# Three of eight query-weight chunks loaded into other buffers, at an earlier point of the program

## The chip, the cores and the metric

The kernel runs on all 8 cores of one Trainium2 chip. Every core executes the same program on its own inputs; there is no exchange between cores. The time is the device time of the slowest core, in microseconds (us), as a median over several runs.

## What is computed

Two layers of a decoder, for a prompt of 512 tokens and a sample group of 8 sequences with 8 new tokens each. Layer 0 is a convolution mixer, layer 1 forgetting attention with 12 heads; each has a cross-attention to 256 memory tokens beside it and is followed by a gated FFN. The change lies in layer 1, where values, queries and keys are projected from the normed tokens:

```python
hp = rmsnorm(xp, norm1[i]); hs = rmsnorm(xs, norm1[i])
zp = hp @ fox_w_in[j]
zs = hs @ fox_w_in[j]
qp, kp, vp, lfp = fox_heads(zp, fox_b_f[j], fox_q_norm[j], fox_k_norm[j])
qs, ks_, vs, lfs = fox_heads(zs, fox_b_f[j], fox_q_norm[j], fox_k_norm[j])
mix_p = fox_prompt(qp, kp, vp, lfp).reshape(xp.shape[0], xp.shape[1], FOX_W)
mix_s = fox_sample(qs, ks_, vs, lfs, cache_fox_k[j], cache_fox_v[j], cache_fox_logf[j],
                   page_table).reshape(xs.shape[0], xs.shape[1], FOX_W)
```

## The kernel before

Every core computes keys and values of the whole prompt and of one sample sequence (520 tokens), but queries only for its own 64 prompt tokens and its 8 sample tokens (72 tokens).

**Weights come in chunks**, numbered in the order of their use: 98 to 105 are the value weights (`C_V`, 390 KB each), 106 to 113 the query weights (`C_Q`, 512 KB each), 114 to 119 the key weights (`C_K`), 120 to 127 the output projection (`C_WO1`), and from 128 (`C_GU1`) the second FFN. Matmuls take fp32 values as a high and a low part. So each chunk passes four stations: SP issues its load into a buffer; ACT copies it into `wH` (`hi_to`, L1008); DVE subtracts that from the raw chunk and writes `wL` (`lo_to`, L442, which counts `lo_done`); PE multiplies three times, high by high, low by high and high by low, and counts `w_used`. `wH` and `wL` have three buffers each, so ACT may start on chunk c when PE has used chunk c-3. Every engine meets the chunks in order, and between them has other work at places fixed in the code.

**Buffers of the loads.** Chunks up to 126 go round four buffers, `raw`: chunk c lies in `raw[c % 4]`, and SP waits for `lo_done` of chunk c-4 before it issues the load of c. From chunk 127 on (`C_LATE`) nine further buffers, `raw_late`, join the ring; they lie on memory that earlier stages no longer need, three of them on the values' tile `vtok` and three behind it. `loaded_at` gives buffer, semaphore and use count of a chunk; `load_to` on SP issues the loads in order of the chunk numbers, each with its wait.

**The stages around the change**, in PE's order: the last FFN chunks of layer 0 (up to 97); the values (L1688: 8 chunks, first columns 0 to 389, then the rest); the queries (`moving`, L1428: 72 tokens, 6 matmuls per chunk); the keys (`product`, L1416, 48 pairs of matmuls per chunk), each with a normalisation by DVE (L729 is its reciprocal); then scores and attention. Beside them, ACT loads the constants `cst` on its own queue when the values begin (L1215), uses them in `selR` (L1224) and takes the square roots of the token norms (L1226 to L1231) around the high parts of chunks 102 and 103, both ahead of the values' second half; it copies the finished values to `vtok` (L1238, L1240) between query chunks, and a half of the queries to `qtok` (L1254) after them. POOL gathers 16 pages of cached keys into `page` (L2085), one as each value chunk and each of the first five query chunks begins, the last three after all queries.

Of the kernel before, what the change touches and what calls it, by code (L numbers as in the profile page):

```python
# [75 lines left out]
C_V = C_DN0 + len(DN_KS) * KD  # L76
C_Q = C_V + 8
# [5 lines left out]
RAW, SLOTS_W = 4, 3  # L83
RAW_LATE, EARLY = 9, 3
RING_LATE = RAW_LATE + RAW
C_LATE = C_GU1 - 1
SCORE_ORDER = (2, 3, 0, 1)
FREE_PAGES = 13
NC_LO = 32


# [69 lines left out]
def build(nc):  # L161
# [3 lines left out]
    def chunk_size(n):  # L165
        if C_DN0 <= n < C_V:
            return P * DN_KS[(n - C_DN0) % len(DN_KS)]
        return 2 * VH if C_V <= n < C_Q else CHUNK

    def chunk(n):  # L170

        if C_DN0 <= n < C_V:
            j, part = divmod(n - C_DN0, len(DN_KS))
            k0 = sum(DN_KS[:part])
            return dram["w_dn0"][j, :, k0 * P:(k0 + DN_KS[part]) * P]
        first = {"w_conv0": C_QM, "w_mem0": C_MEM[0], "w_conv1": C_CONV[1], "w_mem1": C_MEM[1],
                 "w_out0": C_WO0, "w_gu0": C_GU0, "w_v": C_V, "w_q": C_Q, "w_k": C_K,
                 "w_out1": C_WO1, "w_gu1": C_GU1, "w_dn1": C_DN1}
        name = max((c, name) for name, c in first.items() if c <= n)[1]
        return dram[name][n - first[name]]  # L180

    with ExitStack() as ctx:
# [25 lines left out]
        def at(name, shape, offset, dt=F32):  # L208
            size = 4
            for n in shape[1:]:  # L210
                size *= n
            end = offset + size + (-size) % 32
            assert end <= nc.sbuf_usable_end, (name, end)
            return nc.alloc_sbuf_tensor_at(name, shape, dt, offset=offset), end
# [9 lines left out]
        aL_at = top[0]  # L224
        aL = sb("aL", [P, KD, T], F32R)
        raw_at = top[0]
        raw = sb("raw", [P, RAW, CHUNK])
# [4 lines left out]
        tmp_at = top[0]  # L232
        tmp = sb("tmp", [P, 2, T])
        rb_at = top[0]
# [7 lines left out]
        BASE = top[0]  # L242
# [14 lines left out]
        u_all, o = at("u_all", [P, KC, UROW], BASE)  # L257
        u_sample = u_all[:, :, SAMPLE0:UROW]
        yc, o = at("yc", [P, KC, T], o)
        diag, o = at("diag", [P, STEPS, SHIFTS, LANES], o)  # L260
# [5 lines left out]
        prob0, o = at("prob0", [P, 2, 2, NM], o)  # L266
        pT0, o = at("pT0", [P, 2, 4, P], o)
        kmT[0], o = at("kmT0", [P, MP, 2, NM], o)
        kvt[0], o = at("kvt0", [P, MT, 2 * MW], o)
        qm, o = at("qm", [P, MP, T], o)  # L270
        ksT[0], o = at("ksT0", [P, MP, NM], o)
        vs[0], o = at("vs0", [P, MT, MW], o)
        cst0, o = at("cst0", [P, N_CONST0], o)
# [5 lines left out]
        mixH, o = at("mixH", [P, KD, T], o, F32R)  # L279
        r0, o = at("r0", [P, T], o)  # L280
        assert o <= keep_at
        mixL, o = at("mixL", [P, KD, T], shifted_at, F32R)
# [5 lines left out]
        memT, o = at("memT", [P, KD, NM], mixH_at)  # L288
        mL[1], o = at("mL1", [P, KD, NM], mixH_at, F32R)
        mH[1], o = at("mH1", [P, KD, NM], o, F32R)  # L290
        msq, o = at("msq", [P, KD, NM], prob_at)


        gH, o = at("gH", [P, KF, T], BASE, F32R)
        gL, o = at("gL", [P, KF, T], o, F32R)
        xo_at = o
        xo, o = at("xo", [P, KD, TQ], o)
# [3 lines left out]
        lfp, o = at("lfp", [P, NP, NH], o)  # L301
        assert o <= keep_at, o - keep_at


        vtok, o = at("vtok", [P, NT, CH], BASE)
        kT, o = at("kT", [P, HP, T], o)
        page_at = o
        page, o = at("page", [P, NP, CH], o)
        cst, o = at("cst", [P, N_CONST1], o)
        lfs, o = at("lfs", [P, NP, NH], o)  # L310
        selR, o = at("selR", [DH, HP * P], o, F32R)
        assert o <= xo_at, o - xo_at

        xg, o = at("xg", [P, KD, TQ], page_at + 4 * CH * FREE_PAGES)
        aoH, o = at("aoH", [P, KD, TQ], o, F32R)
        aoL, o = at("aoL", [P, KD, TQ], o, F32R)
        assert o <= page_at + 4 * CH * NP

        S, o = at("S", [ROWS, NPAST + NQ], xT_at)
        rn, o = at("rn", [P, T], o)  # L320
        oL, o = at("oL", [P, KD, TQ], o, F32R)
        ncR, o = at("ncR", [DH, SEQ], o, F32R)
        work, o = at("work", [P, 4, NT * NH], o)
        assert o <= aH_at, o - aH_at
        qtok, o = at("qtok", [TQ, D], xT_at)
        qsq, o = at("qsq", [TQ, D], o)
# [5 lines left out]
        lfx, o = at("lfx", [P, NP, ROWS], aH_at)  # L332
        oH, oH_end = at("oH", [P, KD, TQ], o, F32R)
        assert oH_end <= aL_at
        probs, o = at("probs", [P, 2, SEQ], aL_at)
        pT, o = at("pT", [P, 2, TT, P], o)
        pTs, o = at("pTs", [P, NP + 1, ROWS], o)
        os_, o = at("os_", [ROWS, 4 * DH], o)
        assert o <= raw_at
        xtok, o = at("xtok", [TQ, D], sq_at)  # L340
        qT, o = at("qT", [P, UNITS, TQ], qT_at)

        raw_late, homes = [], {0: (oH_end, aL_at), EARLY - 1: (tmp_at, rb_at), EARLY: (BASE, page_at)}
        for s in range(RAW_LATE):
            if s in homes:
                o, limit = homes[s]
            slot, o = at(f"raw_late{s}", [P, CHUNK], o)
# [3 lines left out]
        fH, o = at("fH", [P, KD, TQ], page_at, F32R)  # L351
        fL, o = at("fL", [P, KD, TQ], o, F32R)
        g1H, o = at("g1H", [P, KF, TQ], o, F32R)
        g1L, o = at("g1L", [P, KF, TQ], o, F32R)
        silu1, o = at("silu1", [TQ, 2, GB], o)
        g1, o = at("g1", [TQ, 2, GB], o)
        ytok, o = at("ytok", [TQ, D], o)
# [48 lines left out]

        block = ctx.enter_context(nc.Block())

        def loaded_at(c):

            if c < C_LATE:
                return raw[:, c % RAW, 0:chunk_size(c)], raw_in[c % RAW], c // RAW + 1
            use, s = divmod(c - C_LATE, RING_LATE)
            if s < RAW_LATE:
                return raw_late[s][:, 0:chunk_size(c)], raw_late_in[s], use + 1
            s -= RAW_LATE
            return raw[:, s], raw_in[s], len(range(s, C_LATE, RAW)) + use + 1

        def token_rows(t):

# [1540 lines left out]
        @block.sync  # L1961
        def _(sp):
            loaded = [0]

            def load_to(n):
                while loaded[0] <= min(n, C_END - 1):
                    c = loaded[0]
                    slot, arrived, use = loaded_at(c)
                    if c == C_LATE:

                        sp.wait_ge(w_used, C_K + HP)
                    elif c == C_LATE + EARLY - 1:

                        sp.wait_ge(kT_done, HP)
                        sp.dma_start(out["fox_kT"], kT[:]).then_inc(sp_stored, 16)
                    elif c == C_LATE + EARLY:

                        sp.wait_ge(un_out, HP)
                        sp.wait_ge(stored1, 16 * STORES1)
                        sp.wait_ge(sp_stored, 16)  # L1980
                    if c >= C_LATE + RING_LATE:
                        sp.wait_ge(lo_done, c - RING_LATE + 1)
                    elif c >= C_LATE + RAW_LATE:

                        sp.wait_ge(lo_done, max(n for n in range(C_LATE) if n % RAW == c - C_LATE - RAW_LATE) + 1)
                    elif RAW <= c < C_LATE:
                        sp.wait_ge(lo_done, c - RAW + 1)
                    sp.dma_start(slot, chunk(c)).then_inc(arrived, 16)
                    loaded[0] += 1

            def x_part(i):
                sp.dma_start(xT[:, 2 * i:2 * i + 2], dram["x_T"][:, 2 * i:2 * i + 2]).then_inc(x_in[i], 16)

            load_to(C_QM)
            x_part(0)
            sp.dma_start(vec[:], dram["params"]).then_inc(ev("params_in"), 16)
            load_to(C_QM + 1)
            x_part(1)
            x_part(2)
            x_part(3)  # L2000
            load_to(C_CONV[0] + 1)
            for i in range(2):
                sp.dma_start(memT[:, 4 * i:4 * i + 4], dram["mem_T"][:, 4 * i:4 * i + 4]).then_inc(mem_in[i], 16)
            sp.dma_start(u_sample[:, :, 0:H], dram["hist"]).then_inc(ev("side_in"), 16)
            load_to(C_CONV[1] + 3)
            for c in range(KC):

                sp.wait_ge(u_done, c + 1)
                if c == 0:
                    sp.wait_ge(w_used, C_MEM[0] + N_MEM)  # L2010
                if c >= 2:
                    sp.wait_ge(ov_ready, OV["taps", c - 2] + 1)

                for n in range(2 if c == KC - 1 else 0, SHIFTS):
                    for g in range(SHIFTS):
                        sp.dma_start(shifted[c % 2][LANES * n:LANES * n + LANES, g, :],
                                     u_all[LANES * g:LANES * g + LANES, c, n:n + UCOLS]).then_inc(shifted_in[c % 2], 16)
                load_to(C_CONV[min(c + 1, KC - 1)] + 5)
            load_to(C_END)
            for h in range(2):  # L2020
                sp.wait_ge(y_ready, h + 1)
                sp.dma_start(out["y"][:, 512 * h:512 * h + 512], ytok[:, 512 * h:512 * h + 512]).then_inc(sp_stored, 16)
            sp.wait_ge(sp_stored, 48)
# [235 lines left out]
```

## Time and profile before

| | |
|---|---|
| median of 3 runs (lowest to highest) | 920.25 us (920.25 to 922.39) |
| the profiled execution: device time, and span of its slowest core (core 1) | 919.31 us, 917.5 us |
| PE busy on that core | 865.8 us, 94% of the span |
| DVE, ACT, POOL busy | 554.8 (60%), 366.6 (40%), 93.7 us (10%) |
| DMA, SP's queue (q1): share of the 16 engines' time | 39.3% |
| HBM read and written | 118.45 MB, 4.75 MB |

The span is the time from the first to the last instruction of one core. A row of the timeline gives start, duration, engine, line of the kernel, operation, result and operands, and in brackets how long the engine was idle before it and what ended that. "PEclk" is the clock that TensorE was granted, as a share of full speed.

### The profile page before, as it was taken

The numbers are of one execution on the slowest core, as the hardware profiler recorded it, in microseconds if no ns is written. First come the engines' busy times: TensorE is split into PE (matmuls) and PEld (weight loads), VectorE is DVE, ScalarE is ACT, GpSimd is POOL, SyncE is SP. The second block draws the span as 40 slices with busy tenths as digits, with TensorE's granted clock in tenths as the row PEclk, the third lists the DMA queues.
The fourth block names the chain that finished last, engine by engine and source line by source line (L and its number), as shares of the span: only waits on it lengthen the run. The fifth ranks groups of instructions, "written<-read, shape, count | busy, mean of one in ns | idle before, by whom it ended". The sixth has DMA issues, their size and how long they took to land.

```text
span 917.5 us, 15668 instructions; the slowest of 8 cores (903.3 to 917.5 us)
## 1 busy us (share of the span) xinstructions
PE 865.8 (94%) x6717; PEld 745.9 (81%) x6717; DVE 554.8 (60%) x717; ACT 366.6 (40%) x542; POOL 93.7 (10%) x97
## 2 busy tenths in 40 slices
PE   3998999989999999999999999999998996889998
PEld 3886767569999999999999999999967854445554
DVE  5988767677654444444444435345336885489987
ACT  5553332266432222222222222223245223388775
POOL 0600002200000000000000000001332061000000
PEclk9999999999999999999999999999998997999999
DMA  8544433423333333233332232325469177379992
GB/s 266 175 115 111 139 99 91 97 85 94 114 93 93 93 93 93 93 94 93 93 92 81 81 92 81 110 70 168 158 217 304 56 232 252 135 261 318 341 341 85
DMA packets 38733, 130.74 MB, mean 142 GB/s; under 512 B 6736, under 2 KB 6928, under 8 KB 38408
## 3 DMA queue, kind: packets, MB, share of 16 engines
q1 hardware_dynamic: 34264, 111.61, 39.3%
q0 software_dynamic: 4256, 16.87, 5.8%
q8 instruction: 53, 0.87, 0.4%
q10 hardware_dynamic: 144, 1.25, 0.4%
q14 instruction: 16, 0.13, 0.1%
HBM read 118.45 MB, written 4.75 MB: 134 GB/s over the span
## 4 chain that ended last, share of the span: by engine, by line
PE 80%; DVE 9%; ACT 5%; issue 2%; DMA 2%; another core or an unknown queue 1%; SPq 0%; DVEq 0%; ACTq 0%
PE ps L1416 52%; PE ps L1428 6%; PE ps L1688 5%; PE ps L1630 4%; PE ps L1504 3%; DVE wL L442 3%; ACT wH L1008 2%; DMA raw<-w_conv 1%; DMA raw<-w_k 1%; PE ps L1440 1%; DVE rb L488 1%; PE ps L1844 1%; DVE rb L499 1%; PE ps L1540 1%; PE ps L1802 1%
## 5 line engine op out<-in xcount | busy, mean ns | idle before, releaser
L442 DVE TENSOR_TENSOR wL<-raw,wH 128x1024 fp32r<-128x1024 f32 (+1 forms) x147 | 177.8, 1212 | 159.5 <-ACT wH L1008 158.7
L1008 ACT ACTIVATE wH<-raw 128x1024 fp32r<-128x1024 f32 (+1 forms) x147 | 151.0, 1031 | 180.4 <-PE ps L1416 141.4
L1416 PE MATMUL ps<-aH,wH 128*128 128x260 f32 x992 | 203.2, 286 | 7.4 <-DVE wL L442 4.0
L1416 PE MATMUL ps<-aH,wL 128*128 128x260 f32 x992 | 201.0, 284 | 0.0
L1416 PE MATMUL ps<-aL,wH 128*128 128x260 f32 x992 | 200.8, 284 | 0.0
L1416 PEld LDWEIGHTS ps<-aH,wH 128*128 128x128 f32 x992 | 154.4, 190 | 12.8 <-issue 6.5
L1416 PEld LDWEIGHTS ps<-aH,wL 128*128 128x128 f32 x992 | 154.2, 190 | 0.0
L1416 PEld LDWEIGHTS ps<-aL,wH 128*128 128x128 f32 x992 | 153.8, 190 | 0.0
L1416 PE MATMUL ps<-gH,wH 128*128 128x260 f32 x352 | 71.0, 283 | 0.0
L1416 PE MATMUL ps<-gH,wL 128*128 128x260 f32 x352 | 70.7, 282 | 0.0
L1416 PE MATMUL ps<-gL,wH 128*128 128x260 f32 x352 | 70.7, 282 | 0.0
L442 DVE TENSOR_TENSOR wL<-raw_late,wH 128x1024 fp32r<-128x1024 f32 x47 | 57.4, 1223 | 8.6 <-ACT wH L1008 8.4
L1008 ACT ACTIVATE wH<-raw_late 128x1024 fp32r<-128x1024 f32 x47 | 49.7, 1060 | 13.5 <-PE ps L1428 13.2
L1416 PEld LDWEIGHTS ps<-gL,wH 128*128 128x128 f32 x352 | 54.4, 188 | 0.0
L1416 PEld LDWEIGHTS ps<-gH,wL 128*128 128x128 f32 x352 | 54.2, 188 | 0.0
L1416 PEld LDWEIGHTS ps<-gH,wH 128*128 128x128 f32 x352 | 54.1, 188 | 0.0
L692 DVE TENSOR_TENSOR tmp<-ps,rb 128x520 f32<-128x520 f32 x22 | 15.4, 700 | 58.6 <-PE ps L1416 58.6
L1210 ACT ACTIVATE gH<-tmp 128x520 fp32r<-128x520 f32 x22 | 14.1, 639 | 76.2 <-DVE tmp L695 76.2
L2085 POOL DMA_INDIRECT page<-k_pool,idx x16 | 18.2, 1138 | 247.3 <-PE ps L1416 207.2
L1428 PE MATMUL ps<-wH,fH 128*72 128x512 f32 x88 | 35.3, 401 | 2.3 <-DVE wL L442 1.6
L1428 PE MATMUL ps<-wH,fL 128*72 128x512 f32 x88 | 34.7, 394 | 0.0
L1428 PE MATMUL ps<-wL,fH 128*72 128x512 f32 x88 | 34.6, 393 | 0.0
(365 smaller groups left out, 1294.2 us busy)
## 6 DMA issues: line engine op xcount, KB each, us to landing
raw<-w_gu SPq DMA_DIRECT2D x56, 512.0 KB
raw_late<-w_gu SPq DMA_DIRECT2D x32, 512.0 KB, 6.6
raw<-w_dn SPq DMA_DIRECT2D x24, 512.0 KB
raw<-w_out SPq DMA_DIRECT2D x15, 512.0 KB
raw<-w_conv SPq DMA_DIRECT2D x14, 512.0 KB
raw_late<-w_dn SPq DMA_DIRECT2D x14, 512.0 KB, 8.5
shifted<-u_all SPq DMA_DIRECT2D x88, 72.4 KB, 2.1
raw<-w_mem SPq DMA_DIRECT2D x8, 512.0 KB
```

The source lines that it names most:

```text
L442: nc.vector.tensor_tensor(wL[s][:, 0:size], loaded_at(c)[0], wH[s][:, 0:size].bitcast(F32), ALU.subtract).then_inc(lo_done, 1)
L488: nc.vector.tensor_tensor(rb[:], rb[:], sq[:, (j - 1) % 2], ALU.add).then_inc(sq_added, 1)
L499: link(nc.vector.reciprocal(rb[:], rb[:]))
L692: nc.vector.tensor_tensor(halves(tmp[:, f % 2]), acc(2 * (f % 2) + 1), halves(rb[:]), ALU.mult).then_inc(ur_done, 1)
L1008: nc.scalar.activation(wH[s][:, 0:size], source, ACT.Copy).then_inc(hi_done, 1)
L1210: nc.scalar.activation(gH[:, f], tmp[:, f % 2], ACT.Copy).then_inc(gH_done, 1)
L1416: mm = nc.tensor.matmul(ps[:, 2 * slot + h, 0:HT], weights[s][:, w], a[:, k0 + k, h * HT:(h + 1) * HT], start=(first and k == 0 and n == 0 ...
L1428: mm = nc.tensor.matmul(ps[0:TQ, bank, 0:size], a[:, k0 + k], weights[s][:, at_:at_ + size], start=(first and k == 0 and n == 0), stop=(la ...
L1504: mm = nc.tensor.matmul(ps[LANES * g:LANES * g + LANES, 4, :], diag[:, m, g, :], src[:, g, SHIFTS * m:SHIFTS * m + SEQ], start=(m == 0), s ...
L1630: mm = nc.tensor.matmul(ps[:, 2 * (j % 2) + h, 0:HT], weights[s][:, k * P:(k + 1) * P], a[:, n, h * HT:(h + 1) * HT], start=(n == 0 and i ...
L1688: mm = nc.tensor.matmul(ps[0:rows, v_bank(h, t), 0:VH], a[:, k, t0:t0 + rows], weights[c % SLOTS_W][:, kk * VH:(kk + 1) * VH], start=(k == ...
L2085: pool.indirect_dma_start(out=buffer, out_offset=None, in_=pool_rows, in_offset=bass.IndirectOffsetOnAxis(ap=idx[:, n:n + 1], axis=0)).the ...
```

## The change

Chunks 107, 109 and 111 no longer go through `raw`. They are loaded into `raw_late` 6, 7 and 8, which are moved from behind the other late buffers to the start of the keys' tile `kT`. SP issues the three loads in one place, between those of chunks 101 and 102, after a wait until PE has used every chunk before the values (`w_used` at 98). All later chunks up to 126 take the next of the four `raw` buffers as if the three did not exist (`place`), so the load of chunk c waits for an earlier chunk than before. What each engine computes, and in which order, stays.

```diff
+AHEAD = (6, 7, 8)
+Q_AHEAD = {C_Q + 1: 6, C_Q + 3: 7, C_Q + 5: 8}
...
         kT, o = at("kT", [P, HP, T], o)
...
-        raw_late, homes = [], {0: (oH_end, aL_at), EARLY - 1: (tmp_at, rb_at), EARLY: (BASE, page_at)}
+        raw_late, homes = [], {0: (oH_end, aL_at), EARLY - 1: (tmp_at, rb_at), EARLY: (BASE, kT_at), AHEAD[0]: (kT_at, page_at)}
...
+        def place(c):
+
+            return c - sum(q < c for q in Q_AHEAD)
+
+        def placed(n):
+
+            return next(c for c in range(C_LATE) if place(c) == n and c not in Q_AHEAD)
+
         def loaded_at(c):
 
+            if c in Q_AHEAD:
+                return raw_late[Q_AHEAD[c]][:], raw_late_in[Q_AHEAD[c]], 1
             if c < C_LATE:
-                return raw[:, c % RAW, 0:chunk_size(c)], raw_in[c % RAW], c // RAW + 1
+                n = place(c)
+                return raw[:, n % RAW, 0:chunk_size(c)], raw_in[n % RAW], n // RAW + 1
             use, s = divmod(c - C_LATE, RING_LATE)
             if s < RAW_LATE:
-                return raw_late[s][:, 0:chunk_size(c)], raw_late_in[s], use + 1
+                return raw_late[s][:, 0:chunk_size(c)], raw_late_in[s], use + 1 + (s in AHEAD)
             s -= RAW_LATE
-            return raw[:, s], raw_in[s], len(range(s, C_LATE, RAW)) + use + 1
+            return raw[:, s], raw_in[s], len(range(s, place(C_LATE), RAW)) + use + 1
...
-                        sp.wait_ge(lo_done, max(n for n in range(C_LATE) if n % RAW == c - C_LATE - RAW_LATE) + 1)
-                    elif RAW <= c < C_LATE:
-                        sp.wait_ge(lo_done, c - RAW + 1)
-                    sp.dma_start(slot, chunk(c)).then_inc(arrived, 16)
+                        sp.wait_ge(lo_done, placed(max(n for n in range(place(C_LATE)) if n % RAW == c - C_LATE - RAW_LATE)) + 1)
+                    elif RAW <= c < C_LATE and c not in Q_AHEAD:
+                        sp.wait_ge(lo_done, placed(place(c) - RAW) + 1)
+                    if c == C_V + RAW:
+
+                        sp.wait_ge(w_used, C_V)
+                        for q in Q_AHEAD:
+                            sp.dma_start(loaded_at(q)[0], chunk(q)).then_inc(loaded_at(q)[1], 16)
+                    if c not in Q_AHEAD:
+                        sp.dma_start(slot, chunk(c)).then_inc(arrived, 16)
```

On SP's queue the loads of values, queries and keys stood in this order before (`w_v`, `w_q`, `w_k` are the chunks 98 to 119, `raw_late_125` is the first of the late buffers):

```order
L1988 DMA raw<-w_dn 128x768 [waits lo_done]
L1988 DMA raw<-w_v 128x780 [waits lo_done] x8
L1988 DMA raw<-w_q 128x1024 [waits lo_done] x8
L1988 DMA raw<-w_k 128x1024 [waits lo_done] x6
L1988 DMA raw<-w_out 128x1024 [waits lo_done] x7
L1988 DMA raw_late_125<-w_out 128x1024 [waits w_used]
```

and stand so now (`raw_late_131` to `133` are the buffers 6 to 8):

```order
L2008 DMA raw<-w_dn 128x768 [waits lo_done]
L2008 DMA raw<-w_v 128x780 [waits lo_done] x4
L2006 DMA raw_late_131<-w_q 128x1024 [waits w_used,lo_done]
L2006 DMA raw_late_132<-w_q 128x1024
L2006 DMA raw_late_133<-w_q 128x1024
L2008 DMA raw<-w_v 128x780
L2008 DMA raw<-w_v 128x780 [waits lo_done] x3
L2008 DMA raw<-w_q 128x1024 [waits lo_done] x5
L2008 DMA raw<-w_k 128x1024 [waits lo_done] x6
L2008 DMA raw<-w_out 128x1024 [waits lo_done] x7
L2008 DMA raw_late_125<-w_out 128x1024 [waits w_used]
```

Three query loads now stand ahead of the fifth value load, and five are left behind the values. Of these, 106 waits for chunk 102 as before, 108 for 103 instead of 104, 110 for 104 instead of 106, 112 for 105 instead of 108 and 113 for 106 instead of 109. The first key load, 114, waits for 108 instead of 110, 115 for 110 instead of 111; 116 and later wait for the chunk four numbers before, as they did.

## Rows read from the trace of the kernel before

**Rows 1.** Span and mean granted clock of the two slowest cores.

```profile
core 1: 917.5 us, clock 0.987
core 3: 914.5 us, clock 0.990
```

**Rows 2.** Chain that ended last, core 1: start us, us, what.

```profile
681.54 10.53 DMA raw<-w_k
```

**Rows 3.** Timeline of ACT, core 1, queries and first two key chunks.

```profile
676.05 1.06 ACT L1008 ACTIVATE wH<-raw 128x1024 fp32r<-128x1024 f32 x1 [4.22 <-PE ps L1688]
...
680.74 1.09 ACT L1008 ACTIVATE wH<-raw 128x1024 fp32r<-128x1024 f32 x1
...
683.56 1.06 ACT L1008 ACTIVATE wH<-raw 128x1024 fp32r<-128x1024 f32 x1 [1.11 <-DMA raw<-w_q]
...
687.84 1.06 ACT L1008 ACTIVATE wH<-raw 128x1024 fp32r<-128x1024 f32 x1 [2.60 <-DMA raw<-w_q]
688.80 0.67 ACT L1254 ACTIVATE qtok<-ps,stat 72x512 f32<-72x512 f32 x1
692.09 1.06 ACT L1008 ACTIVATE wH<-raw 128x1024 fp32r<-128x1024 f32 x1 [2.62 <-DMA raw<-w_k]
...
694.98 1.04 ACT L1008 ACTIVATE wH<-raw 128x1024 fp32r<-128x1024 f32 x1
```

**Rows 4.** Timeline of SP's queue, core 1, 676 to 686 us: loads issued.

```profile
678.40 1.90 SPq L1988 DMA_DIRECT2D raw<-w_q  x2
681.54 4.69 SPq L1988 DMA_DIRECT2D raw<-w_k  x3
```

**Rows 5.** Timeline of PE, core 1: end of chunk 111, start of 113 and of 114.

```profile
684.35 0.39 PE L1428 MATMUL ps<-wH,aoL 128*72 128x512 f32 x1
...
690.21 0.45 PE L1428 MATMUL ps<-wH,aoH 128*72 128x512 f32 x1 [2.66 <-DVE wL L442]
...
694.55 0.77 PE L1416 MATMUL ps<-aH,wH 128*128 128x260 f32 x2 [2.49 <-DVE wL L442]
```

**Rows 6.** Stretches of core 1: length, busy PE to POOL, clock, DMA share, GB/s.

```profile
631.00:643.00 12.00, 12.00 (x71) 11.75 (x70) 8.85 (x13) 6.99 (x9) 3.42 (x3) 1.00 0.71 242
...
686.00:691.00 5.00, 2.34 (x10) 1.23 (x11) 1.23 (x1) 1.63 (x2) 0.00 (x0) 1.00 0.99 312
691.00:695.00 4.00, 1.51 (x6) 0.72 (x5) 1.58 (x3) 2.52 (x4) 2.40 (x2) 0.55 1.01 385
```

**Rows 7.** Timeline of DVE, core 1: the last key's reciprocal.

```profile
748.76 3.40 DVE L729 RECIPROCAL rb<-rb 128x520 f32<-128x520 f32 x1 [0.89 <-ACT rb L1272]
```

**Rows 8.** Timeline of ACT and DVE, core 0: first key chunk, last key's reciprocal.

```profile
682.42 1.06 ACT L1008 ACTIVATE wH<-raw 128x1024 fp32r<-128x1024 f32 x1 [0.79 <-DMA raw<-w_k]
...
738.27 3.40 DVE L729 RECIPROCAL rb<-rb 128x520 f32<-128x520 f32 x1 [1.03 <-ACT rb L1272]
```

**Rows 9.** Timeline of ACT, core 1, during the values.

```profile
643.85 0.26 ACT L1226 ACTIVATE stat<-ps,vec 128x4 f32<-128x4 f32 x1 [2.03 <-PE ps L1702]
...
649.39 0.86 ACT L1008 ACTIVATE wH<-raw 128x780 fp32r<-128x780 f32 x1 [4.24 <-PE ps L1688]
650.16 0.68 ACT L1231 ACTIVATE rn<-ps,vec 128x520 f32<-128x520 f32 x1
654.79 1.06 ACT L1238 ACTIVATE vtok<-ps,stat 128x390 f32<-128x390 f32 x2 [3.95 <-PE ps L1688]
```

**Rows 10.** Groups of instructions, core 1: high parts of the late buffers.

```profile
L1008 ACT ACTIVATE wH<-raw_late 128x1024 fp32r<-128x1024 f32 x47 | 49.7, 1060 | 13.5 <-PE ps L1428 13.2
```

**Rows 11.** Timeline of ACT, core 3: third query chunk, first key chunk.

```profile
675.34 1.06 ACT L1008 ACTIVATE wH<-raw 128x1024 fp32r<-128x1024 f32 x1 [4.22 <-PE ps L1688]
...
690.30 1.06 ACT L1008 ACTIVATE wH<-raw 128x1024 fp32r<-128x1024 f32 x1 [2.51 <-DMA raw<-w_k]
```

**Rows 12.** Timeline of DVE, core 1, and chain that ended last, core 0: attention.

```profile
762.98 2.29 DVE L836 TENSOR_REDUCE stat<-ps 96x1 f32<-96x2048 f32 x1 [5.38 <-remote]
...
747.21 4.13 another core or an unknown queue
```

More of the change, by code:

```diff
@@ L305, in build @@
         vtok, o = at("vtok", [P, NT, CH], BASE)
+        kT_at = o
         kT, o = at("kT", [P, HP, T], o)
```

## The prediction

> **What bounds the kernel now.** First the spans: core 1 is the slowest with 917.5 us, core 3 follows with 914.5 [rows 1]. So the time is core 1's, and a gain there of more than 3 us counts only if core 3 gains too. The profiled execution took 919.31 us, its span and 1.81 us around it; that is 0.94 below the median of 920.25.
>
> Next the chain that ended last on core 1. Near the change one link stands out: from 681.54 it waits 10.53 us for one load of key weights [rows 2]. ACT's timeline shows how that came about [rows 3]. The rows are the high parts of the third, sixth, seventh and eighth query chunk (108, 111, 112, 113), then of key chunks 114 and 115. From 676.05 to 680.74 ACT makes three steps of 1.56 us, with a copy of values in each and no wait on a load. Then 112, 113 and 114 each wait for their load, and the steps grow to 2.8, 4.3 and 4.25 us. SP's queue tells why the loads are late [rows 4]: 112 is issued only at 678.40, when chunk 108 has been split, and 113, 114 and 115 behind it. Four buffers are too few for query chunks that are used up in steps of 1.56 us. PE stands behind ACT and DVE: 2.66 us before 113, 2.49 before 114 [rows 5]. DMA meanwhile is 99% busy, and PE's granted clock, 1.00 until 691 us, has a mean of 0.55 from 691 to 695 [rows 6], mostly the lower of its two levels of 1.2 and 2.4 GHz; so the keys begin slowly.
>
> **The queries.** The change removes nothing; it loads 1.57 MB (three chunks of 512 KB) at the start of the values and shortens SP's queue at 678 us. Now 112 waits for the split of 105 and 113 for that of 106; both splits lie before 676.05, so both loads land ahead of their use. The load that SP issues at 678.40 is then 114, not 112.
>
> ACT keeps its step: 112 at 680.74 + 1.56 = 682.30, 113 at 683.86. After 113 comes the copy of the first query half in place of a value copy: 0.96 us from 687.84 to 688.80, and 0.67 [rows 3], so 114 may start at 683.86 + 1.63 = 685.5. It needs two things. PE must have used 111: its last matmul starts at 684.35 and takes 0.39 [rows 5], so 684.74. And 114 must have landed: the load issued at 678.40 took until 683.56, 5.16 us [rows 3, 4]. Both are in time, so ACT's own pace sets it: **692.09 - 685.5 = 6.6 us gained**.
>
> 115 is issued at 681.54, in the place that 114 had. Before, 115's high part began 694.98 - 692.09 = 2.89 us after 114's [rows 3]; at 688.4 it would find its load landed if that takes under 6.8 us. The nearest rows are 5.16 and 10.53 us; the longer one belongs to a load with two others before it, and 115 has one, mostly done. So I take no wait, and keep 692.07 - 688.4 = 3.7 us for the range.
>
> **The keys.** From the high part of 114 to the last reciprocal core 1 takes 748.76 - 692.09 = 56.67 us [rows 3, 7], core 0, whose three loads waited less, 738.27 - 682.42 = 55.85 [rows 8]. I take core 0's length, since PE comes to the keys with waits of some tenths of a us: **0.8 us gained**. The bounds are 0 and 0.82.
>
> **The values.** The three loads go out when PE begins the values, 631 us, beside the constants and the first gathers. SP's new wait holds back 102 alone, which now goes out with the values' start and behind 1.57 MB; 103 waits for a later split anyway. In 631 to 643 the core moved 242 GB/s x 12 us = 2.90 MB [rows 6]; with 1.57 MB more it is 4.47 MB, at the 312 GB/s of a full stretch [rows 6] 14.3 us. All that landed by 643 lands by about 645.4, 103 among it. ACT takes 103 at 649.39 and the root of the norms at 650.16; PE goes on to the second half of the values, for which it needs that root, at 654.79 [rows 9]. If the constants come late, ACT's copy of them and the norms' roots shift; before the first root ACT stood 2.03 us for PE [rows 9]. So the cover is 4 us behind 649.39 and another 4 ahead of it: **cost 0**. Without cover, each us that 103 lands after 654.79 - 0.86 - 0.68 = 653.25 costs one.
>
> **The rest.** POOL's gathers keep their places, and the last three and the store of the values move forward with the queries. Of the FFN's first four loads into `raw`, three wait for one chunk less and one for a later chunk; it costs nothing, as ACT's 13.5 us of waiting on the late buffers are 13.2 us for PE, and loads do not appear [rows 10].
>
> **Sum**: 6.6 + 0.8 = 7.4 us: span 910.1, the profiled execution 911.9, the median 920.25 - 7.4 = **912.9 us**. Core 3 had 690.30 - 675.34 = 14.96 us from 108 to 114 [rows 11] and gets 685.5 - 676.05 = 9.45; it gains 5.5 and comes to 909.0. Core 1 stays the slowest, by 1.1.
>
> **Rivals.**
> 1. *The key loads become the wait.* While gathers run, SP's loads follow each other slowly: 112 to 113 took 4.28 us, 113 to 114 4.25 [rows 3]. If 115 needs 10.53 us after all, 3.7 of the gain go: 916.6. Against it: at 678.40 two loads fewer stand in the queue, and 1.05 MB less has to move before 692. This rival's times lie from 913.9 to 917.
> 2. *The gain is given back in attention.* There DVE waits 5.38 us for something that the profile does not name [rows 12]. If that ends at a fixed time, 7.4 - 5.4 = 2.0 remain: 918.2. Against it: on core 0 the wait starts 10.4 us earlier and is no longer (4.13), so it moves with the core.
> 3. *Slower: the values starve.* At 631 SP's queue holds 107, 109 and 111 ahead of 102 and 103. Everything up to 103 is 4.47 MB and must land by 653.25, in 22.2 us. Below 201 GB/s PE stands before the values' second half; below 4.47 / 29.6 = 151 GB/s the gain is gone; at 135 GB/s 103 lands 10.9 us late, and the time is 923.8. For it: no row shows three loads of SP beside the constants. Against it: this core moved 242 GB/s there with DMA only 71% busy, and 312 when full. The Trainium skill ("DMA: Bandwidth & Descriptors", section "Queues, rings and completion order") says that a DMA engine takes each queue's descriptors in ring order and goes round between the queues that have work; by that rule 102 gets no byte before the three, and shares the rest with constants and gathers, which is this rival's mechanism; the rows of before cannot show it, since SP's queue was short there.
> 4. *It doesn't do what it says*: SP reaches the new wait late and the three loads are not early. The order of SP's queue and the wait for a chunk that PE has used as the values begin leave no room for that; I give it a share of the second rival's chance.
>
> **Chances.** Forecast 0.64, its own range 911 to 914. Rival 1: 0.22. No gain that can be told, rivals 2 and 4: 0.08. Rival 3 ending slower: 0.06. About 0.3% (2.8 us) is what a measurement tells from no change: so faster 0.86, same 0.08, slower 0.06. Low end: if core 1's 5.38 us shrinks to core 0's 4.13 and the runs fall as the profiled one did against the median, 912.9 - 1.25 - 0.94 = 910.7; I put 910.5. High end: rival 1 in full, 917.
>
> **What would show it.** Right: three `w_q` loads issued at the values' start; ACT's high parts of 112, 113 and 114 at 1.6 us steps without a wait on DMA; PE idle under 1 us before the first key product, at a clock of 1.00; 103's high part still waiting for PE. Wrong: a wait on a `w_k` load at 114 or 115 (rival 1), attention longer than before (rival 2), or PE idle in the values (rival 3).

## The result, and the profile after

The changed kernel takes 911.69 us (median of 4 runs, 910.42 to 912.68), the kernel before, beside it, 920.25. The ratio is 0.990, 95% interval 0.9877 to 0.9922. The profiled execution took 912.13 us; its slowest core is now core 3. (Mean spans over several runs, given further on, leave out runs in which some core's mean clock was under 0.975; the profiled execution of e7_before_late_after_pages is such a run, and times are read from its cores 0 to 3 alone.) The lines of the kernel have moved: L1008 is now L1022, L1416 is L1430, L1688 is L1702, L729 is L743, L1224 is L1238, L836 is L850.

Spans of the cores of the changed kernel, with their clock (before: [rows 1]):

```profile
core 1: 905.3 us, clock 0.990
core 2: 907.8 us, clock 0.988
core 3: 910.2 us, clock 0.988
...
core 7: 899.4 us, clock 0.997
```

**The queries.** ACT's timeline on core 1, changed kernel, from chunk 108 to 115; the copies between the high parts are left out up to 113. It answers to [rows 3]:

```profile
669.49 1.06 ACT L1022 ACTIVATE wH<-raw 128x1024 fp32r<-128x1024 f32 x1 [4.22 <-PE ps L1702]
...
674.19 1.08 ACT L1022 ACTIVATE wH<-raw_late 128x1024 fp32r<-128x1024 f32 x1
...
675.75 1.10 ACT L1022 ACTIVATE wH<-raw 128x1024 fp32r<-128x1024 f32 x1
...
677.31 1.12 ACT L1022 ACTIVATE wH<-raw 128x1024 fp32r<-128x1024 f32 x1
678.26 0.71 ACT L1268 ACTIVATE qtok<-ps,stat 72x512 f32<-72x512 f32 x1
678.83 1.08 ACT L1022 ACTIVATE wH<-raw 128x1024 fp32r<-128x1024 f32 x1
...
681.75 1.04 ACT L1022 ACTIVATE wH<-raw 128x1024 fp32r<-128x1024 f32 x1
```

The three brackets "<-DMA" at 112, 113 and 114 are gone. From 111 on the steps are 1.56, 1.56 and 1.52 us, and 115 follows 114 after 2.92 us, as before. From 108 to 114 core 1 takes 678.83 - 669.49 = 9.34 us instead of 16.04.

PE then begins the keys without idle time. This is its timeline on core 1, the last matmul of the queries and the first of the keys (before: [rows 5]):

```profile
680.96 0.40 PE L1442 MATMUL ps<-wH,aoL 128*72 128x512 f32 x1
681.32 0.47 PE L1430 MATMUL ps<-aH,wH 128*128 128x260 f32 x2
```

Its clock as the keys begin is 1.00, where [rows 6] had 0.55: the stretches of core 1 over the queries' end and the keys (columns as there):

```profile
672.00:687.00 15.00, 15.00 (x84) 10.26 (x84) 12.38 (x24) 12.25 (x20) 9.38 (x10) 1.00 0.95 280
687.00:691.00 4.00, 4.00 (x36) 4.00 (x35) 2.64 (x3) 1.26 (x2) 0.68 (x2) 1.00 1.00 358
```

The last key's reciprocal on core 1 (DVE's timeline), to be held against [rows 7], is 734.72 - 678.83 = 55.89 us behind chunk 114, where it was 56.67; and DVE's unnamed wait in attention is what it was [rows 12]:

```profile
734.72 3.40 DVE L743 RECIPROCAL rb<-rb 128x520 f32<-128x520 f32 x1 [0.85 <-ACT rb L1286]
...
748.93 2.29 DVE L850 TENSOR_REDUCE stat<-ps 96x1 f32<-96x2048 f32 x1 [5.37 <-remote]
```

**The values** still take 54.88 us from chunk 98 to 108 on all eight cores, but the cover, the time by which ACT is ready ahead of PE, is thinner than it was. SP's queue on core 3 shows the three loads, and ACT's timeline what they delay:

```profile
629.89 1.27 SPq L2006 DMA_DIRECT2D raw_late<-w_q  x3
631.21 8.11 SPq L2008 DMA_DIRECT2D raw<-w_v  x4
```

```profile
645.99 1.70 ACT L1238 ACTIVATE selR<-cst 32x768 fp32r<-32x768 f32 x2 [8.43 <-DMA cst<-consts]
...
651.17 0.68 ACT L1245 ACTIVATE rn<-ps,vec 128x520 f32<-128x520 f32 x1
653.43 1.06 ACT L1252 ACTIVATE vtok<-ps,stat 128x390 f32<-128x390 f32 x2 [1.58 <-PE ps L1702]
```

It is the constants that come late. Of the DMA issues on core 3 between 612 and 665 us (result, operand, queue, count, size, us to landing) this row is before's

```profile
cst<-consts ACTq DMA_DIRECT2D x1, 1224.0 KB, 6.4
```

and these are the changed kernel's:

```profile
raw_late<-w_q SPq DMA_DIRECT2D x3, 512.0 KB, 6.5
cst<-consts ACTq DMA_DIRECT2D x1, 1224.0 KB, 15.4
```

ACT copies the constants and takes the roots behind them, so the root that PE needs for the second half ends at 651.85, and ACT then stands only 1.58 us for PE. [Rows 9] had 3.95 us there, and so had every core before; now it is 1.35 us (core 5) to 3.96. On core 1 the constants came with a wait of 4.99 us, and chunk 103, which stood for PE in [rows 9], now waits for its load; ACT's rows for constants, 103 and the copy behind the root:

```profile
637.36 1.70 ACT L1238 ACTIVATE selR<-cst 32x768 fp32r<-32x768 f32 x2 [4.99 <-DMA cst<-consts]
...
643.33 0.86 ACT L1022 ACTIVATE wH<-raw 128x780 fp32r<-128x780 f32 x1 [1.66 <-DMA raw<-w_v]
...
648.23 1.07 ACT L1252 ACTIVATE vtok<-ps,stat 128x390 f32<-128x390 f32 x2 [3.46 <-PE ps L1702]
```

The FFN's late buffers are waited for as before: their group on core 1 stands 13.2 us for PE at L1442, as in [rows 10], and 4.3 us more for PE in the values, which belongs to the three new high parts; no load ends a wait:

```profile
L1022 ACT ACTIVATE wH<-raw_late 128x1024 fp32r<-128x1024 f32 x50 | 52.9, 1060 | 17.7 <-PE ps L1442 13.2 <-PE ps L1702 4.3 <-DVE stat L972 0.2
```

**Where the time went**, by the starts of the same rows on every core (us). "Start" is the high part of chunk 98, "keys done" the last row of L729/L743, "rest" the span from there:

| core | start, before / after | 108 to 114 | start to keys done | rest |
|---|---|---|---|---|
| 0 | 614.2 / 616.8 | 13.35 / 9.33 | 4.0 less | 167.7 / 168.55 |
| 1 | 621.2 / 614.6 | 16.04 / 9.34 | 7.5 less | 168.7 / 170.6 |
| 2 | 615.5 / 617.9 | 14.81 / 9.32 | 4.75 less | 166.7 / 169.15 |
| 3 | 620.5 / 619.8 | 14.96 / 9.41 | 4.65 less | 168.4 / 169.4 |
| 4 | 615.0 / 615.1 | 13.99 / 9.34 | 5.3 less | 162.9 / 167.8 |
| 5 | 618.7 / 618.5 | 16.22 / 9.55 | 7.1 less | 165.2 / 168.3 |
| 6 | 613.5 / 616.5 | 13.53 / 9.34 | 4.15 less | 165.55 / 171.3 |
| 7 | 617.5 / 613.1 | 15.83 / 9.35 | 7.25 less | 165.35 / 166.2 |

The slowest core's span fell by 917.5 - 910.2 = 7.3 us: 1.36 because core 3 began the values earlier than core 1 had (the start differs from run to run on every core, in both kernels), 6.6 in values, queries and keys, and 0.7 was lost behind them. The rest grew on every core, by 0.8 to 5.75 us, most of it in attention. On cores 0, 2 and 3 it grew by 0.8, 2.45 and 1.0 us, much as DVE's unnamed wait did there (from 4.16, 3.31 and 5.29 us to 4.92, 6.14 and 6.36); on core 1 that wait stayed as it was. On cores 4, 5 and 6 PE waits longer for the last gathered page of values: 2.52, 4.62 and 4.49 us, for 1.01, 2.84 and 1.66 before. On core 7 it waits less (2.58 for 3.25). On cores 1, 4 and 6 another 0.5 to 1.7 us came behind attention; TensorE's clock from 45 to 60 us behind the start of the last reciprocal was 0.77, 0.78 and 0.66 there (1.00, 1.00 and 0.89 before). These rows are the summary for tile `page` on core 6, 720 to 790 us; before

```profile
DMA to landing us min/median/max: 3.7/4.9/13.2
```

and changed, with PE's wait for it from its timeline (1.66 us before):

```profile
DMA to landing us min/median/max: 3.8/5.9/16.1
```

```profile
764.16 3.28 PE L1858 MATMUL ps<-page,pTs 128*32 128x256 f32 x24 [4.49 <-DMA page<-v_pool,idx]
```

### The profile page after: what moved, and what is told of

Read it like the earlier page. It is cut to its first block, busy times and chain, and to the rows that moved or that the text cites. A ratio compares the mean times of both kernels' runs of the same rounds, so it can differ in the third digit from the quotient of the medians.

```text
span 910.2 us, 15669 instructions; the slowest of 8 cores (899.4 to 910.2 us)
## 1 busy us (share of the span) xinstructions
PE 866.3 (95%) x6717; PEld 745.1 (82%) x6717; DVE 552.1 (61%) x717; ACT 366.4 (40%) x542; POOL 92.1 (10%) x97
## 3 DMA queue, kind: packets, MB, share of 16 engines
HBM read 118.45 MB, written 4.75 MB: 135 GB/s over the span
## 4 chain that ended last, share of the span: by engine, by line
PE 76%; DVE 12%; ACT 6%; issue 3%; DMA 1%; another core or an unknown queue 1%; SPq 0%; DVEq 0%; ACTq 0%
PE ps L1430 49%; PE ps L1442 6%; PE ps L1702 5%; PE ps L1644 4%; PE ps L1518 3%; ACT wH L1022 3%; DVE wL L456 3%; DVE rb L743 2%; PE ps L1500 1%; DMA raw<-w_conv 1%; PE ps L1454 1%; PE ps L1858 1%; DVE rb L513 1%; PE ps L1554 1%
## 5 line engine op out<-in xcount | busy, mean ns | idle before, releaser
L456 DVE TENSOR_TENSOR wL<-raw,wH 128x1024 fp32r<-128x1024 f32 (+1 forms) x144 | 175.1, 1219 | 145.8 <-ACT wH L1022 139.7
L1022 ACT ACTIVATE wH<-raw 128x1024 fp32r<-128x1024 f32 (+1 forms) x144 | 148.0, 1032 | 168.6 <-PE ps L1430 141.3
L1430 PE MATMUL ps<-aH,wH 128*128 128x260 f32 x992 | 202.6, 285 | 3.7 <-DVE u_all L540 2.6
L1430 PE MATMUL ps<-aH,wL 128*128 128x260 f32 x992 | 200.5, 284 | 0.0
L1430 PE MATMUL ps<-aL,wH 128*128 128x260 f32 x992 | 200.0, 283 | 0.0
L1430 PEld LDWEIGHTS ps<-aH,wH 128*128 128x128 f32 x992 | 153.7, 189 | 8.4 <-DVE u_all L540 3.4
L1430 PEld LDWEIGHTS ps<-aH,wL 128*128 128x128 f32 x992 | 153.5, 189 | 0.0
L1430 PEld LDWEIGHTS ps<-aL,wH 128*128 128x128 f32 x992 | 153.1, 189 | 0.0
L1430 PE MATMUL ps<-gH,wH 128*128 128x260 f32 x352 | 71.0, 283 | 0.0
L1430 PE MATMUL ps<-gH,wL 128*128 128x260 f32 x352 | 70.7, 282 | 0.0
L1430 PE MATMUL ps<-gL,wH 128*128 128x260 f32 x352 | 70.7, 282 | 0.0
L456 DVE TENSOR_TENSOR wL<-raw_late,wH 128x1024 fp32r<-128x1024 f32 x50 | 61.1, 1223 | 13.4 <-ACT wH L1022 12.9
L1022 ACT ACTIVATE wH<-raw_late 128x1024 fp32r<-128x1024 f32 x50 | 52.9, 1060 | 17.7 <-PE ps L1442 13.2
L1430 PEld LDWEIGHTS ps<-gL,wH 128*128 128x128 f32 x352 | 54.4, 188 | 0.0
L1430 PEld LDWEIGHTS ps<-gH,wL 128*128 128x128 f32 x352 | 54.2, 188 | 0.0
L1430 PEld LDWEIGHTS ps<-gH,wH 128*128 128x128 f32 x352 | 54.1, 188 | 0.0
L706 DVE TENSOR_TENSOR tmp<-ps,rb 128x520 f32<-128x520 f32 x22 | 15.4, 700 | 58.6 <-PE ps L1430 58.6
L1224 ACT ACTIVATE gH<-tmp 128x520 fp32r<-128x520 f32 x22 | 14.1, 639 | 76.2 <-DVE tmp L709 76.2
L1442 PE MATMUL ps<-wH,fH 128*72 128x512 f32 x88 | 35.2, 401 | 2.3 <-DVE wL L456 1.6
L1442 PE MATMUL ps<-wH,fL 128*72 128x512 f32 x88 | 34.7, 394 | 0.0
L1442 PE MATMUL ps<-wL,fH 128*72 128x512 f32 x88 | 34.6, 393 | 0.0
```

The lines of the kernel that those rows point to most:

```text
L456: nc.vector.tensor_tensor(wL[s][:, 0:size], loaded_at(c)[0], wH[s][:, 0:size].bitcast(F32), ALU.subtract).then_inc(lo_done, 1)
L706: nc.vector.tensor_tensor(halves(tmp[:, f % 2]), acc(2 * (f % 2) + 1), halves(rb[:]), ALU.mult).then_inc(ur_done, 1)
L1022: nc.scalar.activation(wH[s][:, 0:size], source, ACT.Copy).then_inc(hi_done, 1)
L1224: nc.scalar.activation(gH[:, f], tmp[:, f % 2], ACT.Copy).then_inc(gH_done, 1)
L1430: mm = nc.tensor.matmul(ps[:, 2 * slot + h, 0:HT], weights[s][:, w], a[:, k0 + k, h * HT:(h + 1) * HT], start=(first and k == 0 and n == 0 ...
L1442: mm = nc.tensor.matmul(ps[0:TQ, bank, 0:size], a[:, k0 + k], weights[s][:, at_:at_ + size], start=(first and k == 0 and n == 0), stop=(la ...
```

## Experiments: the queries

**e1_no_shift.** The three loads stay early; every other chunk keeps the buffer and the wait of the kernel before. So as many bytes move early as in the change, but no other load is issued earlier.

```diff
-                n = place(c)
-                return raw[:, n % RAW, 0:chunk_size(c)], raw_in[n % RAW], n // RAW + 1
+                return raw[:, c % RAW, 0:chunk_size(c)], raw_in[c % RAW], sum(n not in Q_AHEAD for n in range(c % RAW, c + 1, RAW))
...
-                        sp.wait_ge(lo_done, placed(place(c) - RAW) + 1)
+                        sp.wait_ge(lo_done, c - RAW + 1)
...
```

> Chunks 107, 109 and 111 are loaded early as in the change, but every other chunk keeps its old buffer and its old wait (chunk c for c-4). Theory (the time of issue decides): 112, 113 and 114 are issued behind the splits of 108, 109 and 110 as before, so ACT waits for the loads of 112 to 114 as before and the time is that of the kernel before, 919 to 921 us. Rival (fewer bytes in the crowded stretch decide): 1.57 MB have left it, the waits at 112 to 114 shrink to under 2 us in sum and the time is 912 to 915 us.

Measured: 0.9995 of the kernel before (0.9884 to 1.0107), profiled 920.38 us. From 108 to 114 the cores take 13.85 to 17.12 us, as before the change. ACT on core 1, chunks 108, 112, 113 and 114 (this kernel's lines are one lower):

```profile
669.74 1.06 ACT L1021 ACTIVATE wH<-raw 128x1024 fp32r<-128x1024 f32 x1 [4.22 <-PE ps L1701]
...
676.15 1.06 ACT L1021 ACTIVATE wH<-raw 128x1024 fp32r<-128x1024 f32 x1
680.61 1.06 ACT L1021 ACTIVATE wH<-raw 128x1024 fp32r<-128x1024 f32 x1 [2.77 <-DMA raw<-w_q]
684.70 1.06 ACT L1021 ACTIVATE wH<-raw 128x1024 fp32r<-128x1024 f32 x1 [2.47 <-DMA raw<-w_k]
```

So 1.57 MB less to move during the queries gains nothing that can be told; in the traces the gain is all in the time at which 112, 113 and 114 are issued.

**e2_one_ahead** and **e3_two_ahead.** Chunk 111 alone, then 109 and 111, are loaded early; the rest goes round `raw` as in the change.

```diff
-Q_AHEAD = {C_Q + 1: 6, C_Q + 3: 7, C_Q + 5: 8}
+Q_AHEAD = {C_Q + 5: 8}
...
```

```diff
-Q_AHEAD = {C_Q + 1: 6, C_Q + 3: 7, C_Q + 5: 8}
+Q_AHEAD = {C_Q + 3: 7, C_Q + 5: 8}
...
```

> Only chunk 111 goes ahead. Theory (time of issue): 113 takes the place in SP's queue that 112 had and lands in time, 114 takes the place of 113, is issued near 680 and lands about 8 us later, some 2.3 us after ACT is ready for it; so a gain of about 4 to 5 us, 915 to 916 us. Rival (bytes): a third of the gain, 917.4 us.

> Chunks 109 and 111 go ahead, 107 stays in the ring. Theory (time of issue): 114 still waits for the split of 108, as with three, so the time is the changed kernel's, 911 to 913 us, ACT without a wait at 112 to 114; and the constants land some 2 us earlier, as 0.52 MB less go beside them. Rival (bytes): two thirds of the gain, 914.5 us.

Measured: one ahead 0.9853 (0.9728 to 0.9979), two ahead 0.9848 (0.975 to 0.9945); the profiled execution with one took 912.67 us, less than the 915 to 916 expected. Intervals this wide don't tell the two apart, but the traces do. With one, 108 to 114 takes 10.65 to 13.45 us, on core 1 with waits of 1.8, 1.7 and 1.3 us for 113, 114 and 115; with two it takes 9.33 us on all cores and no wait is left at 112 to 114. The third chunk adds nothing to that.

**e4_six_more.** Six more loads of 512 KB, into pages that are still free, stand behind the three and ahead of 102; POOL waits for them before its sixth gather.

```diff
                         for q in Q_AHEAD:
                             sp.dma_start(loaded_at(q)[0], chunk(q)).then_inc(loaded_at(q)[1], 16)
+                        spare = page[:, 5:13, :].rearrange("p n c -> p (n c)")
+                        for i in range(6):
+                            sp.dma_start(spare[:, CHUNK * i:CHUNK * i + CHUNK], chunk(C_Q + i)).then_inc(ev("spare_in"), 16)
...
+            pool.wait_ge(ev("spare_in"), 96)
             key_pages(5, FREE_PAGES)
```

> As the change, with six more loads of 512 KB into unused pages behind the three, ahead of chunk 102 (extra work, its data is not used; POOL waits for them before its sixth gather). Theory (the cover of the values is nearly used up: 1.6 us were left on core 3): 102 and 103 land about 10 us later, PE stands before the second half of the values for 4 to 9 us, and the time is 915 to 920 us. Rival (the cover is still large, or SP's loads give way to those of other queues): no wait of PE, 911 to 913 us.

Measured: profiled 924.64 us (the change 912.13), ratio 0.998 (0.9853 to 1.0107). 98 to 108 grows from 54.88 to 63.2 to 68.0 us, 108 to 114 stays 9.34. The values starve, more than was expected. ACT's wait for chunk 102 on core 1, and that core's DMA issues from 620 to 665 us:

```profile
660.17 0.85 ACT L1022 ACTIVATE wH<-raw 128x780 fp32r<-128x780 f32 x1 [11.92 <-DMA raw<-w_v]
```

```profile
page<-w_q SPq DMA_DIRECT2D x6, 512.0 KB, 19.5
raw<-w_v SPq DMA_DIRECT2D x4, 390.0 KB, 24.2
raw_late<-w_q SPq DMA_DIRECT2D x3, 512.0 KB, 7.6
```

The loads land in the order of their issue: median 7.6 us for the first three, 19.5 for the six behind them, 24.2 for the values' loads behind those. So rival 3's mechanism is real; the change only stays short of it. The rule of the Trainium skill that the prediction set beside this rival ("DMA: Bandwidth & Descriptors", section "Queues, rings and completion order": a DMA engine takes the descriptors of one queue in ring order) agrees with these three rows.

**e8_constants_first.** Chunk 102 goes out first, and the three loads wait for the constants.

```diff
+                        sp.dma_start(slot, chunk(c)).then_inc(arrived, 16)
+                        sp.wait_ge(ev("side_in"), 32)
                         for q in Q_AHEAD:
...
-                    if c not in Q_AHEAD:
+                    if c not in Q_AHEAD and c != C_V + RAW:
```

> The change, with chunk 102 issued first and the three early query loads held back until the constants have landed. Theory: the copy of constants on ACT waits under 1 us for them (8.4 on core 3 with the change), chunk 102 is split at about V + 23 us again, PE's idle time before the values' second half is as long or shorter; chunks 98 to 108 still take 54.9 us and 108 to 114 still 9.3 to 9.6, so the time is that of the change, 911 to 913 us. Rival: the loads come too late for 111 or 109 or hold back the gathers, 108 to 114 takes 11 us or more, and the time is 914 to 917.

Measured: 0.995 (0.9921 to 0.9978), about 914.7 us and so above what was expected. The constants come sooner: ACT waits 0 to 2.9 us for them, where it waited 3.5 to 8.9 in the changed kernel and under 1 us was expected. But chunk 103 now stands behind the three loads. ACT on core 4, constants and chunk 103:

```profile
636.09 1.70 ACT L1238 ACTIVATE selR<-cst 32x768 fp32r<-32x768 f32 x2 [2.87 <-DMA cst<-consts]
...
649.11 0.85 ACT L1022 ACTIVATE wH<-raw 128x780 fp32r<-128x780 f32 x1 [8.72 <-DMA raw<-w_v]
```

On seven cores 103 is waited for, 4.65 to 8.72 us, except on core 1; on cores 0, 4 and 7 98 to 108 grows to 55.8, 56.8 and 55.5 us. 108 to 114 stays 9.3. The theory held in the main for the constants and missed what is late next. That the kernel as a whole is slower than the change is not shown: e9 below measures the change itself at 0.9940.

## Experiments: attention

**e6_before_moved.** The kernel before, with late buffers 6 to 8 where the change puts them.

```diff
-        raw_late, homes = [], {0: (oH_end, aL_at), EARLY - 1: (tmp_at, rb_at), EARLY: (BASE, page_at)}
+        raw_late, homes = [], {0: (oH_end, aL_at), EARLY - 1: (tmp_at, rb_at), EARLY: (BASE, kT_at), 6: (kT_at, page_at)}
```

> The kernel before, with late buffers 6 to 8 at the place that the change gives them, and no load moved. Theory A (the place changes nothing, all of the change is in the time of the loads): time within 0.3% of the kernel before, chunks 108 to 114 in 13.4 to 16.2 us, the stretch from the last reciprocal of the keys to the end 163 to 169 us as before. Rival D (the new place itself lengthens attention): that stretch is 166 to 171 us and the time 921 to 925.

Measured: 1.0008 (0.9988 to 1.0028); 108 to 114 in 14.4 to 17.9 us, a little above what was expected. The place alone does nothing to the time: over 12 runs the mean span is 911.6 us on cores 0 to 3 and 913.1 on cores 4 to 7, and 911.8 and 913.4 over 25 runs of the kernel before on the same chip. But the rest is 163.8 to 172.2 us here, wider than in the profile of before, and the last gathers on cores 0 to 3 land in up to 13.4, 16.1, 16.9 and 17.9 us. So the long rest comes without any early load.

**e5_late_after_pages** and **e7_before_late_after_pages.** SP holds the FFN's first loads and the store of the keys (1560 KB) until all pages of values have landed, in the changed kernel and in the kernel before.

```diff
                         sp.wait_ge(w_used, C_K + HP)
+                        for G in range(4):
+                            sp.wait_ge(page_in[G], 128)
```

> SP here waits for all pages of values before it issues the FFN's first loads and the store of the keys. Theory A (attention grew because these transfers share the DMA engines with the last gathers): on core 6 the last gather lands within 11 us of its issue (13.2 before, 16.1 with the change), PE's wait for it falls from 4.5 us to under 1.7, attention is 2 to 4 us shorter on cores 2, 4 and 6 than with the change, and the time is 908 to 910.5 us. Rival B (the gathers are limited by their own descriptors or by the other core of the pair): they land in 13 to 16 us still and the time is 911 to 913. Rival C: the FFN's first loads now come too late, PE waits for them, 913 to 917.

> The kernel before, with the same edit as the run that holds the FFN's first loads back until the pages of values have landed. Theory A: the gathers here landed in about 13 us, of which the loads beside them cost a few; the time falls by 1 to 3 us, to 917 to 919.5. Rival B: no change, 919.5 to 921.5. Rival C (late FFN loads): 921.5 to 925.

Measured: e5 0.9902 (0.987 to 0.9933) and e7 0.998 (0.9948 to 1.0012) of the kernel before; neither shows a gain over its own base. In the traces the gathers land early. For core 3 of e5 this is the summary for `page` (for core 6, which the expectation names, the profile gives no landing times here; PE does not wait for a page there):

```profile
DMA to landing us min/median/max: 4.0/4.9/6.3
```

On cores 0 to 3 the last gather lands after 6.3 to 7.8 us in e5 and 6.5 to 8.1 in e7; on the same cores and chip it takes 13.3 to 18.4 us in e8 and 13.4 to 17.9 in e6, where nothing is held back. So theory A was right on the gathers, and on four cores also on the end: cores 0 to 3 of e5 have a rest of 161.8 to 163.9 us, those of e7 161.8 to 165.3. Over 11 runs of e7 the mean span of these four cores is 906.3 us, 5.5 less than before's 911.8; on cores 4 to 7 it is 912.8, and 913.4 before. On the other die stands the unnamed wait at the sample's maximum, which that edit leaves: cores 5 to 7 of e5 wait there for 4.9 to 5.4 us and keep a rest of 170 to 171, and they set the time.

**e9_change_again** and **e10_two_late_after_pages.** The change once more, and beside it two chunks ahead with the edit of e5 (the diffs are those of e3 and e5 together).

> The change as it is, again, to stand beside the next run on the same chip. Both theories: 0.988 to 0.992 of the kernel before, chunks 98 to 108 in 54.9 us, 108 to 114 in 9.3 to 9.6. On the four cores of one die the unnamed wait of about 5 us at the sample's maximum, on the four of the other die the last gather landing 14 to 18 us after its issue.

> Two early query chunks (109 and 111) and the FFN's first loads and the store of the keys held back until the pages of values have landed. Theory A: 108 to 114 is 9.3 us, the values keep 54.9 us with PE's first wait shorter than with three, the last gather lands in 8 to 11 us, so the cores of the die without the unnamed wait end 4 to 6 us earlier than in the change run beside it; those of the other die, which have the unnamed wait of 5 us, gain nothing, so the time is 0 to 2.5 us below that run. Rival: the unnamed wait goes too when its die's DMA queues are shorter, and the time falls by 4 to 6 us. Second rival: the FFN's loads come late and the time is above that run.

Measured: e9 0.9940 (0.9905 to 0.9976), a little above what was expected; on its cores 2 and 3 the unnamed wait is 9.4 and 9.3 us long. e10 0.9894 (0.9868 to 0.9921; median 910.66 us, 906.17 to 911.7): 0.0046 x 920.25 = 4.2 us below e9, though the intervals still overlap a little, and e10 differs from e9 by two edits, between which no run divides this. In e9 the last gather lands after 15.3 to 17.7 us on cores 4 to 7, in e10 after 6.9 to 8.3. The spans of the first and the last two of these cores, e9:

```profile
core 4: 906.9 us, clock 0.992
...
core 6: 906.7 us, clock 0.992
core 7: 907.8 us, clock 0.994
```

and e10, with core 2, its slowest:

```profile
core 2: 907.0 us, clock 0.990
...
core 4: 898.2 us, clock 0.999
...
core 6: 901.0 us, clock 0.994
core 7: 896.3 us, clock 0.999
```

Cores 4 to 7 gain 6 to 14 us, part of it from an earlier start of the values; their rest falls from 168.8 to 172.2 to 161.9 to 163.8. Cores 0 to 3 keep the unnamed wait of up to 5.4 us and set the end. Over 8 runs of e9 and 6 of e10 the mean span falls from 907.0 to 904.7 us on cores 0 to 3 and from 906.5 to 900.0 on cores 4 to 7. The gain over e9 is larger than the 0 to 2.5 us expected; that e9's unnamed waits were long may be a part of it. Against the first measurement of the change (0.990) e10 is no better than can be told.

## Why the prediction was right, and where it was not

- **The queries: right in mechanism and size.** Forecast 16.04 to 9.45 us on core 1, measured 9.34, gain 6.70 for 6.6. e1 shows that it is the time of issue, e2 and e3 that two places suffice.
- **The keys: right on core 1** (0.78 for 0.8). On core 3 they took 56.71 us, 0.9 more than before, so it gained 4.65 us for the 5.5 forecast. Chunk 115's high part came 2.57 us late there, but PE did not stand for it, and core 2, where 115 was in time, lost 0.7 as well; so these 0.9 us can't be put down to 115, and their cause is open. On cores 5 and 7 ACT waited 1.7 and 1.2 us for the load of 115, which is rival 1's wait; their keys took 56.1 and 55.9 us, so it cost 0.3 us at most.
- **The values: the cost of 0 is right, the cover was mis-sized.** The prediction asked when chunk 103 lands, and took 4 us of cover behind it and 4 ahead of it. On core 1 103 landed at about 643.3, 18.6 us after the three loads went out (forecast 14.4), and the sign named for it, a high part of 103 that still waits for PE, was not there. But the constants were later still on core 3: 15.4 us to landing for 6.4. Left over was 1.58 us there, 1.35 on core 5, 3.46 on core 1. e4 and e8 show what lies behind it: with more loads ahead, or with 103 behind the three, PE does stand.
- **"The rest: 0" failed as a statement on the profile.** The stretch behind the keys was 0.8 to 5.75 us longer, in rival 2's place but not by rival 2's mechanism. The unnamed wait did not end at a fixed time: on core 1 it ended at 748.93 us, where it had ended at 762.98. It was 4.9, 5.4, 6.1 and 6.4 us on cores 0 to 3, and on cores 4, 5 and 6 PE waited longer for the gathers. e5, e7 and e10 show that the FFN's loads and the store of the keys, on the same DMA engines, make the gathers late; e6 shows the same late gathers in a kernel that loads as before. So this growth can't be put down to the early loads. What made it larger in these runs than in the profile of before is not settled. The keys of neighbouring cores (0 and 1, 2 and 3, and so on) ended 5 to 10 us apart before and 2 to 4 us apart after, each counted from its own core's start; that such cores now gather at the same time and so delay each other is an idea that no run tried.
- **"Core 1 stays the slowest" failed**, as its start of the values lay 6.6 us apart in the two profiles. The sum of 7.4 against 7.3 measured hides this: up to the end of the keys core 1 gained 7.5 us and core 3 4.65. That the two figures lie so close is in part luck. The medians fell by 8.6 us, and in e9 the ratio of 0.9940 is worth 5.5.

## What to carry to other kernels

A load that waits for a buffer of a short ring is made early by taking other loads out of the ring, and only as many are needed as the ring was short: two did here what three do. What was put ahead in a queue delayed the loads behind it and those of another queue beside it, so ask of each transfer that then lands later, those on other queues too, who waits for it; here the constants came nearer to costing time than the next chunk of the same queue. A gain on one core is worth what the next slowest core leaves of it, and which core that is must not be read from one execution.

## What was not expected of the hardware

- The unnamed wait at L850 appears, in every kernel, on all four cores of one die (cores 0 to 3, or 4 to 7) and on none of the other, at the same place of the program: on cores 0 to 3 before, after, in e9 and e10, on cores 4 to 7 in e1 to e8. It is 2.0 to 9.4 us long, mostly about 5. e1 to e4, e5 to e8, and e9 with e10 ran on three chips, and on each the die stayed the same. In e5 DVE and ACT both begin again at about 750.5 us on core 7, after standing for 5.4 and 5.3 us; the PE rows that they follow end by 745.8. A load of 16 KB on the queue that the profile calls "instruction" begins near that point, but on the die that doesn't wait as well. Its cause is open.
- After the wait of 4.49 us on core 6, PE's next 24 matmuls took 3.28 us, where they took 1.93 before; the late gather was paid a second time in the clock, which was 0.58 from 764 to 767.5 us there, and 0.85 from 765 to 775. On core 5, behind a wait of 4.62 us, they took 3.48 at 0.57.
